# An expert's rows beyond 64: sets of 32 over four column groups instead of sets of 64 over two

### Which function is being tuned?

```
sums   = h @ exp_w1[e] + exp_b1[e]              # 1024 -> 2 x 1024, f32
gate   = min(sums_gate, 7);  up = clip(sums_up, -7, 7)
hidden = gate * sigmoid(1.702 * gate) * (up + 1)
y     += gate_of_row * (hidden @ exp_w2[e] + exp_b2[e])   # 1024 -> 1024, f32
```

### What was edited?

Rows beyond 64 are cut into sets of 32 (`MORE` = 6 sets at most). The set of places 64 to 95 goes through the dual body; each further set that has rows goes ahead of it through `further_pass`, now a loop. In both, hidden and output sums use the 32-row form over four column groups. The selection matrix holds each place of the set twice (columns 0 to 31 and 32 to 63), so that the two partial outputs, which lie on different partitions, are both spread and added. The gate's steps on DVE and ACT and the transposes for these rows cover 256 columns instead of 512. The routing code counts sets instead of passes.

```diff
+MORE = (256 - SLOTS) // FEW
...
+            def few_hidden_chunk(o, rows, k):
+
+                first, last = k == W1_ORDER[0], k == W1_ORDER[-1]
+                for r in range(4):
+                    ins = pe.matmul(o[32 * r:32 * r + 32].rearrange("p (g n) -> p g n", g=2), rows[:, 0:FEW],
+                                    gate_and_up(k, r), start=first, stop=last, tile_position=(0, 32 * r))
+                if first:
+                    for r in range(4):
+                        ins = pe.matmul(o[32 * r:32 * r + 32], ones[32 * r:32 * r + 1, 0:FEW],
+                                        exp_b1[32 * r:32 * r + 1, :], start=False, stop=False,
+                                        tile_position=(32 * r, 32 * r))
+                return ins
+
             def few_hidden_sums(e):
 
                 pe.wait_ge(b1_in, 16 * e + 16)
                 for k in W1_ORDER:
                     pe.wait_ge(w1_in[k - k % 2], 16 * e + 16)
-                    rows, first, last = gathered_rows(k)[:, 0:FEW], k == W1_ORDER[0], k == W1_ORDER[-1]
-                    for r in range(4):
-                        ins = pe.matmul(bank[4][32 * r:32 * r + 32].rearrange("p (g n) -> p g n", g=2), rows,
-                                        gate_and_up(k, r), start=first, stop=last, tile_position=(0, 32 * r))
-                    if first:
-                        for r in range(4):
-                            ins = pe.matmul(bank[4][32 * r:32 * r + 32], ones[32 * r:32 * r + 1, 0:FEW],
-                                            exp_b1[32 * r:32 * r + 1, :], start=False, stop=False,
-                                            tile_position=(32 * r, 32 * r))
-                    ins.then_inc(w1_used, 1)
+                    few_hidden_chunk(bank[4], gathered_rows(k), k).then_inc(w1_used, 1)
...
+            def few_output_part(o, rows, r, used=None):
+
+                for half in range(2):
+                    for part in range(2):
+                        at = 64 * half + 32 * part
+                        ins = pe.matmul(o[at:at + 32], rows[:, part, 32 * r:32 * r + 32],
+                                        w2[2 * r + part][:, 512 * half:512 * half + 512], start=(r == 0), stop=(r == 3),
+                                        tile_position=(0, at))
+                        if half and used:
+                            ins.then_inc(used, 1)
+                return ins
+
             def few_output_sums(e):
 
                 pe.wait_ge(hiddenT_ready, e + 1)
                 for r in range(4):
                     pe.wait_ge(w2_in[2 * r], 16 * e + 16)
-                    for half in range(2):
-                        for part in range(2):
-                            at = 64 * half + 32 * part
-                            ins = pe.matmul(bank[6][at:at + 32], hiddenT[:, part, 32 * r:32 * r + 32],
-                                            w2[2 * r + part][:, 512 * half:512 * half + 512], start=(r == 0), stop=(r == 3),
-                                            tile_position=(0, at))
-                            if half:
-                                ins.then_inc(w2_used, 1)
+                    few_output_part(bank[6], hiddenT, r, w2_used)
...
-                hidden_sums(more_rows, e).then_inc(ov["hidden"], 1)
-                turn_hidden(bank[7], ov["act"], n, ov["turned"])
+                pe.wait_ge(b1_in, 16 * e + 16)
+                for k in W1_ORDER:
+                    pe.wait_ge(w1_in[k - k % 2], 16 * e + 16)
+                    ins = few_hidden_chunk(bank[4], more_rows(k), k)
+                ins.then_inc(ov["hidden"], 1)
+                turn_hidden(bank[7], ov["act"], n, ov["turned"], 2)
                 pe.wait_ge(ov["copied"], n)
-                for k in range(KD):
-                    pe.wait_ge(w2_in[k - k % 2], 16 * e + 16)
-                    ins = output_chunk(bank[4], hiddenT_ov, k)
+                for r in range(4):
+                    pe.wait_ge(w2_in[2 * r], 16 * e + 16)
+                    ins = few_output_part(bank[4], hiddenT_ov, r)
                 ins.then_inc(ov["y"], 1)
                 spread_out(ov["y_copied"], n, spreadT_ov, y_ov, ov["done"])
...
-                hidden_bias(e, 6)
                 for k in W1_ORDER[0:4]:
-                    hidden_chunk(more_rows(k), k, 6).then_inc(w1_used, 1)
+                    few_hidden_chunk(bank[6], more_rows(k), k).then_inc(w1_used, 1)
                 for k in W1_ORDER[4:8]:
                     pe.wait_ge(w1_in[k - k % 2], 16 * e + 16)
-                    ins = hidden_chunk(more_rows(k), k, 6)
+                    ins = few_hidden_chunk(bank[6], more_rows(k), k)
                     if k == W1_ORDER[-1]:
                         ins.then_inc(ov["hidden"], 1)
                     hidden_chunk(gathered_rows(k), k).then_inc(w1_used, 1)
-                turn_hidden(bank[7], ov["act"], n, ov["turned"])
+                turn_hidden(bank[7], ov["act"], n, ov["turned"], 2)
                 next_rows(e)
                 turn_hidden(bank[6], hidden_ready, e + 1, hidden_turned)
                 pe.wait_ge(ov["copied"], n)
                 turn_gathered(e + 2)
                 pe.wait_ge(hiddenT_ready, e + 1)
-                for k in range(KD):
-                    pe.wait_ge(w2_in[k - k % 2], 16 * e + 16)
-                    ins = output_chunk(bank[4], hiddenT_ov, k)
-                    if k == KD - 1:
+                for r in range(4):
+                    pe.wait_ge(w2_in[2 * r], 16 * e + 16)
+                    ins = few_output_part(bank[4], hiddenT_ov, r)
+                    if r == 3:
                         ins.then_inc(ov["y"], 1)
-                    output_chunk(bank[6], hiddenT, k).then_inc(w2_used, 1)
+                    for k in (2 * r, 2 * r + 1):
+                        output_chunk(bank[6], hiddenT, k).then_inc(w2_used, 1)
...
-                        with pe.If(count > 2 * SLOTS):
-                            with pe.Fori(1, 3) as m:
-                                with pe.If(count > (m + 1) * SLOTS):
+                        before = pe.value_load(before_int_i[0:1, bass.ds(e, 1)], min_val=0, max_val=MORE * N_EXP)
+                        after = pe.value_load(after_int_i[0:1, bass.ds(e, 1)], min_val=1, max_val=MORE * N_EXP)
+                        with pe.If(count > SLOTS + FEW):
+                            with pe.Fori(1, MORE) as m:
+                                with pe.If(count > (m + 2) * FEW):
                                     further_pass(before + m, e)
                         two_passes(after, e)
...
-            def activation(hidden_sem, gate_sem, tanh_sem, ready_sem, own_steps, n, sums, first_bank=4):
-
-                sums_of = psum[:, 512 * first_bank:512 * first_bank + 1024].rearrange("p (b g n) -> p b g n", b=2, g=2)
+            def activation(hidden_sem, gate_sem, tanh_sem, ready_sem, own_steps, n, sums, first_bank=4, banks=2):
+
+                sums_of = psum[:, 512 * first_bank:512 * (first_bank + banks)].rearrange("p (b g n) -> p b g n", b=banks, g=2)
+                gate, up, tanh_, hid_ = (v[:, 0:256 * banks] for v in (gate_part, up_part, gate_tanh, hidden))
                 dve.wait_ge(hidden_sem, sums)
-                dve.tensor_scalar(gate_part.rearrange("p (b n) -> p b n", b=2), sums_of[:, :, 0, :], 7.0, None,
+                dve.tensor_scalar(gate.rearrange("p (b n) -> p b n", b=banks), sums_of[:, :, 0, :], 7.0, None,
                                   ALU.min).then_inc(gate_sem, 1)
-                dve.tensor_scalar(up_part.rearrange("p (b n) -> p b n", b=2), sums_of[:, :, 1, :], 7.0, -7.0, ALU.min,
+                dve.tensor_scalar(up.rearrange("p (b n) -> p b n", b=banks), sums_of[:, :, 1, :], 7.0, -7.0, ALU.min,
                                   ALU.max).then_inc(own_steps["clipped"], 1)
                 dve.wait_ge(gate_sem, n)
                 dve.wait_ge(own_steps["clipped"], n)
-                dve.scalar_tensor_tensor(up_part, up_part, 1.0, gate_part, ALU.add,
-                                         ALU.mult).then_inc(own_steps["up_times_gate"], 1)
+                dve.scalar_tensor_tensor(up, up, 1.0, gate, ALU.add, ALU.mult).then_inc(own_steps["up_times_gate"], 1)
                 dve.wait_ge(own_steps["up_times_gate"], n)
                 dve.wait_ge(tanh_sem, n)
-                dve.scalar_tensor_tensor(hidden, gate_tanh, 1.0, up_part, ALU.add, ALU.mult).then_inc(ready_sem, 1)
+                dve.scalar_tensor_tensor(hid_, tanh_, 1.0, up, ALU.add, ALU.mult).then_inc(ready_sem, 1)
...
-            def further_rows(n, e, p):
+            def further_rows(n, e, places):
 
                 for i in range(NT):
-                    ins = dve.tensor_scalar(select_ov[:, i, :], iota[:, SLOTS * p:SLOTS * p + SLOTS],
-                                            slot_of[:, i, bass.ds(e, 1)], None, ALU.is_equal)
+                    for part in range(2):
+                        ins = dve.tensor_scalar(select_ov[:, i, FEW * part:FEW * part + FEW], places,
```

(60 more changed lines are left out.)

### What did one profiled run look like?

How to read it: one execution, slowest core, us unless ns; L and a number is a source line. 1 busy time by engine, 2 the same in 40 slices (tenths; PEclk the granted TensorE clock), 3 DMA queues, 4 the chain that set the end, 5 groups by cost and what they waited for, 6 DMA issues and landing times.

```text
span 2187.6 us, 29279 instructions
## 1 busy us (share of the span) xinstructions
PE 1954.6 (89%) x10890; PEld 1119.8 (51%) x10891; DVE 833.9 (38%) x1549; ACT 453.1 (21%) x879; POOL 222.8 (10%) x124
## 2 busy tenths in 40 slices
PE   6999998987899878877877898999999999999997
PEld 3767766521233222211222332476499976648996
DVE  2233233334131231243132413224367744426776
ACT  1322221100010000000000001112345431014543
POOL 0000000012212222222122212000000000000000
PEclk9999999878999999988999999999999999999999
DMA  9245581789998999999999989933266645333662
GB/s 355 97 157 190 221 238 55 294 335 425 422 391 336 425 426 426 426 425 425 426 425 426 427 326 424 399 117 106 54 197 182 192 124 130 130 106 104 184 179 80
DMA packets 189168, 590.99 MB, mean 270 GB/s; under 512 B 10579, under 2 KB 110738, under 8 KB 153140
## 3 DMA queue, kind: packets, MB, share of 16 engines
q1 hardware_dynamic: 187084, 587.69, 70.9%
q10 hardware_dynamic: 2024, 2.46, 0.4%
HBM read 589.05 MB, written 2.63 MB: 270 GB/s over the span
## 4 chain that ended last, share of the span: by engine, by line
PE 66%; DMA 27%; DVE 3%; ACT 2%; issue 1%; SPq 0%; ACTq 0%; DVEq 0%
DMA lower<-in_exp_w 26%; PE psum L2051 12%; PE psum L1450 8%; PE psum L1804 6%; PE psum L2063 5%; PE psum L1554 5%; PE psum L1559 5%; PE psum L1816 3%; PE psum L1844 3%; PE psum L1586 3%; PE psum L1532 2%; PE psum L1538 1%; PE psum L1458 1%; PE psum L1878 1%; DMA lower<-in_mod_w 1%
## 5 line engine op out<-in xcount | busy, mean ns | idle before, releaser
L960 POOL COPY upper<-upper 128x2048 f32<-128x2048 f32 x120 | 222.6, 1896 | 1131.1 <-PE psum L1866 781.6
L1816 PE MATMUL psum<-lower,upper 128*32 128x512 f32 x1152 | 177.7, 741 | 104.3 <-DMA lower<-in_exp_w 98.0
L1804 PE MATMUL psum<-lower,upper 128*64 128x512 f32 x1024 | 235.3, 610 | 35.5 <-DMA lower<-in_exp_w 35.5
L2051 PEld LDWEIGHTS psum<-rounded 128*128 128x128 f32 x2112 | 258.6, 189 | 3.4
L2051 PE MATMUL psum<-rounded 128*128 128x256 f32 x2112 | 260.1, 283 | 0.0
L2519 DVE TENSOR_SCALAR upper<-psum 128x512 f32<-128x512 f32 x34 | 23.6, 693 | 530.4 <-PE psum L1816 282.6
L1804 PEld LDWEIGHTS psum<-lower,upper 128*64 128x64 f32 x1024 | 70.6, 137 | 198.8 <-issue 138.8
L1450 PE MATMUL psum<-upper,lower 128*128 128x256 f32 (+1 forms) x880 | 166.3, 389 | 4.1 <-ACT upper L1006 4.1
L1816 PEld LDWEIGHTS psum<-lower,upper 128*32 128x32 f32 x1152 | 33.6, 122 | 238.5 <-DMA lower<-in_exp_w 128.4
L1450 PEld LDWEIGHTS psum<-upper,lower 128*128 128x128 f32 (+1 forms) x880 | 129.5, 174 | 36.6 <-issue 11.5
L1206 ACT ACTIVATE upper<-upper 128x512 f32<-128x512 f32 x32 | 20.2, 632 | 541.1 <-DVE upper L2519 541.1
(11 more groups left out here) (390 smaller groups left out, 2087.5 us busy)
## 6 DMA issues: line engine op xcount, KB each, us to landing
lower<-in_exp_w SPq DMA_DIRECT2D x128, 2048.0 KB, 24.9
upper<-in_exp_w SPq DMA_DIRECT2D x128, 1024.0 KB, 19.9
lower<-in_ffn_w_up SPq DMA_DIRECT2D x88, 512.0 KB, 5.4
lower<-in_mod_w SPq DMA_DIRECT2D x12, 2048.0 KB, 10.4
lower<-in_w_in SPq DMA_DIRECT2D x12, 2048.0 KB, 9.7
lower<-in_ffn_w_down SPq DMA_DIRECT2D x44, 512.0 KB, 5.7
lower<-in_odd_w_in SPq DMA_DIRECT2D x8, 2048.0 KB, 11.1
lower<-in_even_w_in SPq DMA_DIRECT2D x7, 2048.0 KB, 13.3
```

The lines of the kernel that those rows point to most:

```text
L960: pool.tensor_copy(w2_pair[j], w2_ahead[j]).then_inc(w2_in[2 * j], 16)
L1804: ins = pe.matmul(bank[first_bank + r % 2][64 * half:64 * half + 64].rearrange("p (g n) -> p g n", g=2), rows, gate_and_up(k, r), start=Fa ...
L1816: ins = pe.matmul(bank[4][32 * r:32 * r + 32].rearrange("p (g n) -> p g n", g=2), rows, gate_and_up(k, r), start=first, stop=last, tile_po ...
L2051: ins = pe.matmul(bank[4 + b][:, T * g:T * g + T], w[:, g, k, :], x[:, k, :], start=(k == m == 0), stop=(k == KD - 1 and m == 2))
```

### How long did it take before?

| what | value |
|---|---|
| time, median of 3 runs (lowest to highest) | 2186.3 us (2185.24 to 2191.02) |
| the profiled execution: its time, its span | 2189.34 us, 2187.6 us |
| busy share of the span, PE / DVE / ACT / POOL | 89% / 38% / 21% / 10% |
| chain that ended last: PE, DMA | 66%, 27% |
| of it, loads of expert weights | 26% |
| hidden sums of 64 rows, L1804 | 1024 records |
| hidden sums of 32 rows, L1816 | 1152 records |
| the two dual bodies, from their first matmul to the last | 614.2 to 670.2 us, 1248.8 to 1304.8 us |

### Did it help?

About level: a run takes 0.47% less time than it did.

The changed kernel takes 2178.04 us (median of 20 runs) against 2187.86 us for the kernel before (20 runs): a ratio of 0.9953, 95% interval 0.9942 to 0.9964, that is 10.3 us less (0.0047 x 2187.86). One of the 20 runs of the changed kernel took 9616.68 us and is not in the ratio; the other 19 lie between 2172.93 and 2186.27 us. The forecast was 23 us less. The profiled execution of after spans 2180.2 us, 7.4 us less than before. The gather of rows beyond 64 appears twice in its trace, once in each dual body; so no further pass ran, and neither expert has more than 96 rows.

What follows compares the result with a forecast made beforehand. The prediction took expert-weight loading (DMA) as the bound, except behind two dual bodies where TensorE is late. Savings of 6.8, 3.4 and 1 to 1.5 us, about 11.5 us a body, twice 23 us, gave 2163 us, between 2156 and 2186.

Steps and rivals of the forecast that it cites:

- the added selects on DVE should hide under the previous expert's output sums: Ahead of a dual body: DVE's extra selects were to run during the previous expert's output sums; no cost was counted.
- The sum itself: Per dual body: savings in hidden sums, output sums, and DVE steps with transposes were to total about 11.5 us.
- The hidden sums: In a dual body: 64 records at 13.9 us become the 32-row form at 7.1 us, removing 6.8 us.
- the output sums: In a dual body: half of the 13.95 us, 7.0 us, falls to 3.5 us, saving 3.4 us.
- The third term: Between hidden sums and transposes: DVE's four steps handle half the columns, two of four transposes go; 1 to 1.5 us.
- That TensorE's time comes back almost whole: Behind both dual bodies: TensorE time removed shortens the kernel almost equally, up to lost transfer time, about 15.2 and 12.2 us.
- The way to the slow side: An expert with over 96 rows needs a further serial pass, 22 to 25 us; both: about 2210 us; slower: 0.09.

### Why was the prediction right and wrong?

The forecast was 2163 us, 23 us less than before; measured was a ratio of 0.9953, 10.3 us less. The direction and the place of the gain were right, its size was less than half. That the measured median, 2178.04 us, lies inside the stated range (2156 to 2186) is luck: the loss that brought it there was not among the reasons given.

**The step that failed: "the added selects on DVE should hide under the previous expert's output sums".** An expert with more than 64 rows takes a dual body, in which TensorE first gathers the rows beyond 64 by a selection matrix that DVE writes (the selects). The change writes it by four DVE instructions instead of two, since each place stands in it twice. They do lie under the previous expert's output sums and what follows, but so do GpSimd's four copies of `exp_w2`, 7.40 us back to back, and while they run each select gets through about once per copy: four took 6.87 us, against 0.68 us with no copy running. They ended so late that TensorE stood idle for 2.49 us, in each of the two dual bodies, and after that idle time TensorE's granted clock was 0.64 and 0.58, near the lower of its two levels, where the gather took 3.32 and 3.52 us instead of 1.77 us. This is the main cause of the small gain: the wait and the slow clock cost about 4.2 us in the first body and 7.4 us in the second. With the four selects kept and only the copies ahead of a dual body held until the selects were done, the kernel took 0.9914 of the time before (0.9897 to 0.9932), 18.8 us less; with two selects that read the places twice instead of four, 0.9929 (0.9911 to 0.9947); and the kernel before with nothing but its two selects split into four got slower, 1.0054 (1.0040 to 1.0069). The Trainium skill states the mechanism in "SBUF — State Buffer", section "Who interferes with whom": VectorE and GpSimd share a pair of ports as an exclusive lock held for a whole instruction, and a `tensor_scalar` can be among the instructions that need it. The traces agree: a select under the copies had a median of 1.93 us, alone 0.24 us. The runs show that the copies hold the selects up; that it is the ports through which they do, no run shows by itself. It could have been seen beforehand: the kernel before had its two selects at 3.10 us under the same copies, with 1.2 us to spare, and two more at the same price did not fit into that. The order decided it, and by little: the four selects began 0.57 us behind the first copy (609.26 against 608.69 us), so by these rows a start some 1.25 us earlier would have let all four finish ahead of the copies. That is an estimate, not a run.

**The sum itself was somewhat too large.** A dual body was to be 11.5 us shorter. Without the wait it is 46.33 us instead of 55.96, 9.6 us shorter. The hidden sums gave about 5.8 us (30.65 to 24.89), not 6.8, and the output sums 2.4 us (13.95 to 11.52), not 3.4. I had taken the pace of unbroken runs, 0.111 and 0.217 us a record. In the dual body the two forms alternate: eight 32-row records between 64-row ones take 1.00 us, while 32 in one run take 3.57, or 0.89 for eight; eight 64-row records take 1.87 us, where an unbroken run of 64 takes 13.91, or 1.74 for eight. That is some 0.24 us for each of eight pairs of blocks, 1.9 us a body, and it accounts for the difference. Alternating between two sets of rows is not what costs it: in the kernel before, the output sums alternated too, both sets in the 64-row form, and 64 records took 13.95 us, 1.74 for eight. The Trainium skill says in "TensorEngine Tiling (Array Packing)", section "Tiling Modes", that a change of tiling mode drains the engine. The longer blocks agree with that. No run of the changed sums without the alternation was made, so the drain as their cause is argued, not shown.

Together the two account for the profiled execution, which is 7.4 us shorter than before: of the 15.6 us that it lacks of the forecast 23, the waits and the slow clock took 11.6 and the sum that was too large 3.8.

**The third term, 1 to 1.5 us of DVE's steps and transposes, was right**: the idle time ahead of the transposes went from 1.20 us to nothing and the transposes from 0.75 to 0.51 us. TensorE's lines of the timeline, first body, before and after:

```profile
648.20 0.75 PE L1838 MATMUL psum<-lower,upper 128*128 128x128 f32 x4 [1.20 <-DVE upper L2529]
...
644.89 0.51 PE L1844 MATMUL psum<-lower,upper 128*128 128x128 f32 x2
```

**That TensorE's time comes back almost whole was right**, with a condition that I had not named. Twice 9.6 is 19.3 us, and the two kernels without the wait whose copies for the next expert still started among the output sums gained 15.5 us (11.6 to 19.5) with two selects and 18.8 us (14.9 to 22.5) with the copies held. But when the hold reached the copies for every expert, those behind a dual body began 48.2 us after its start instead of 36.0 us with only the copies ahead of it held; the bodies were as short, and the time was 1.0004 of before (0.9990 to 1.0018). The loads wait for these copies (the DMA queue's longest wait for one was 22.6 us instead of 10.3 us), and the transfers behind the body ran at 283 GB/s, as before the change. What frees the buffers has to move with the matmuls.

**The way to the slow side**, an expert with over 96 rows and so a further pass ahead of the dual body, did not come about: the trace holds none.

### What carries over to other kernels?

Small DVE instructions that run while GpSimd copies in SBUF are to be priced from rows of that stretch, not from their size: here each cost about a whole copy (a median of 1.93 us against 0.24 us alone), so their number counted and not their columns. Put ahead of the copies, four took 0.68 us in all. Before adding work to an engine that is off the critical path, read how much time it has left before it is waited for (1.2 us here), and add to the lateness what the TensorE clock takes afterwards (1.7 and 4.9 us here). Before holding back a copy that frees a buffer, look for the load that waits for it. Where two matmul forms are to alternate, take their pace from a stretch where they do: here it was 1.00 and 1.87 us for eight records, against 0.89 and 1.74 us in unbroken runs.

### What was not expected of the hardware?

A wait of 2.49 us ahead of a dual body was followed by a slow clock of very different length in one and the same execution: 1.7 us lost in the first body, 4.9 us in the second. And a 128x32 select cost as much under GpSimd's copies (1.93 us at the most) as one of 128x64 (1.93 us), while alone it took 0.24 us. The 128x256 step behind the selects did the same: 2.08 us under the copies in the kernel before, 0.42 us in the changed kernel, where the copies had ended.
